# Gated tiles stored as they are, and transposed by the DMA that reloads them

### What does this kernel compute?

```python
    mu = jnp.mean(o, -1, keepdims=True)
    var = jnp.mean(jnp.square(o - mu), -1, keepdims=True)
    o = ((o - mu) * lax.rsqrt(var + LN_EPS)).reshape(B, L, RET_VW) * gn_gain.astype(jnp.float32)
    y = (jax.nn.silu(g.astype(jnp.float32)) * o).astype(x.dtype) @ w_out
...
        xp = _layer_norm(ALPHA * xp + fp, ln_gain[i], ln_bias[i])
```

### What was edited?

The gated tile is stored with the tokens on the partitions, straight from GpSimd's product (four buffers in place of two). The DMA that reloads a chunk for the out-projection transposes it. TensorE's four transposes and VectorE's scaled copy of each step are gone. The channel scale is multiplied once into the 16 row tiles of `w_out` (`fold`, in place, 128x1024 bf16 each) on VectorE, in the last units. The sample rows keep their transposes on TensorE, without the scale.

```diff
-    gscr = nc.dram_tensor("gscr", [16, 128, 16, 128], BF16).ap()
+    gscr = nc.dram_tensor("gscr", [16, 128, 2048], BF16).ap()
...
-        gt = [at(f"gt{i}", a0 + 25088 + 1024 * i, [128, 512], BF16) for i in range(2)]
+        gt = [at(f"gt{i}", a0 + 31232 + 1024 * i, [128, 512], BF16) for i in range(4)]
-        gTo = [at(f"gTo{i}", a0 + 31232 + 1024 * i, [128, 4, 128], BF16) for i in range(4)]
...
 # TensorE
-            def gated(g):
-                pt, free = take(('gT', g), Z)
-                need(free)
-                transposes(Z, gt[g % 2], 4, 128, gT_full, (gt_pool, g + 1))
...
                 for t in range(16):
-                    if k % 8 == 0 and nh == 0 and t % 4 == 0 and k != 8:
+                    if k == 0 and nh == 0 and t % 4 == 0:
+                        need((fold_dve, t + 4))
+                    if k % 8 == 0 and nh == 0 and t % 4 == 0 and k > 8:
                         need(slab_need(s + t // 4))
...
-                        proj(n, order(n)[2 * c + 1], {6: (gT_dve, g - 1)} if g > 1 else {})
+                        proj(n, order(n)[2 * c + 1], {})
...
-                    if g > 0:
-                        gated(g - 1)
...
 # VectorE
-            def gated(g):
-                h = g // 16
-                if g >= 4:
-                    dve.wait_ge(gst[g % 4], 16 * (g // 4))
-                dve.tensor_tensor(gTo[g % 4][:], v3(bankb[Z][:, 0:512], 4),
-                                  gncol[:, h * 4:(h + 1) * 4].unsqueeze(2).to_broadcast([128, 4, 128]), ALU.mult)._wait_ge(gT_full, g + 1).then_inc(gT_dve, 1)
+            def fold(s):
+                w, n = slab_need(s)
+                for t in range(4):
+                    r = row4[s % 6][:, t, :]
+                    if t == 0:
+                        dve.wait_ge(w, n)
+                    dve.tensor_scalar(r, r, gncol[:, 4 * (s - 12) + t:4 * (s - 12) + t + 1], None, ALU.mult).then_inc(fold_dve, 1)
...
                         state(g)
-                    if g > 1:
-                        gated(g - 2)
+                    if n == NU - 1 and c > 0:
+                        fold(11 + c)
+                    if n == NU and c == 0:
+                        fold(15)
...
 # GpSimd
                 pool.wait_ge(sg_act, g + 1)
-                if g >= 2:
-                    pool.wait_ge(gT_full, g - 1)
-                pool.tensor_tensor(gt[g % 2][:], on[g % 2][:], sg[g % 3][:], ALU.mult)._wait_ge(on_act, g + 1).then_inc(gt_pool, 1)
+                if g >= 4:
+                    pool.wait_ge(gst[g % 4], 16 * (g // 4))
+                pool.tensor_tensor(gt[g % 4][:], on[g % 2][:], sg[g % 3][:], ALU.mult)._wait_ge(on_act, g + 1).then_inc(gt_pool, 1)
...
 # SyncE
-                sp.wait_ge(gT_dve, g + 1)
-                sp.dma_start(out=gscr[tc][:, 4 * h:4 * h + 4, :], in_=gTo[g % 4][:]).then_inc(gst[g % 4], 16)
+                sp.wait_ge(gt_pool, g + 1)
+                sp.dma_start(out=gscr[tc][:, 512 * h:512 * h + 512], in_=gt[g % 4][:]).then_inc(gst[g % 4], 16)
...
-                sp.dma_start(out=gTi[tc % 3][:], in_=gscr[tc]).then_inc(gi_ld[tc % 3], 16)
+                sp.dma_start_transpose(out=gTi[tc % 3][:], in_=gscr[tc]).then_inc(gi_ld[tc % 3], 16)
```

More of the change, by code:

```diff
@@ L222, in build_program @@
         po_full = sem("po_full")
-        gT_full = sem("gT_full")
         sp_full = sem("sp_full")
@@ L257, in build_program @@
         mv_dve = sem("mv_dve")
-        gT_dve = sem("gT_dve")
+        fold_dve = sem("fold_dve")
         ss_dve = sem("ss_dve")
@@ L366, in bank_read @@
                 return strn_dve, strn_no[a] + 1
-            done = {'sg': sg_act, 'sc': sc_dve, 'kT': kd_act, 'pu': s_dve, 'su': ss_dve, 'po': on_act, 'gT': gT_dve,
+            done = {'sg': sg_act, 'sc': sc_dve, 'kT': kd_act, 'pu': s_dve, 'su': ss_dve, 'po': on_act,
                     'spos': son_act, 'sp': sp_act, 'sy': sy_dve, 'fl': fl_act, 'set': set_dve}[k]
@@ L616, in tensor_program @@
                 flush(tc - 2)
-                if tc == 4:
-                    gated(NG - 1)
             for hf in range(2):
@@ L943, in sample_gated @@
                 no = strn_no[('g', h)]
-                dve.tensor_tensor(gTs[:, h * 4:(h + 1) * 4, :], v3(bankb[Z][:, 0:4 * NS], 4),
-                                  gncol[:, h * 4:(h + 1) * 4].unsqueeze(2).to_broadcast([128, 4, NS]), ALU.mult)._wait_ge(strn_full, no + 1).then_inc(strn_dve, 1)
+                dve.tensor_copy(gTs[:, h * 4:(h + 1) * 4, :], v3(bankb[Z][:, 0:4 * NS], 4))._wait_ge(strn_full, no + 1).then_inc(strn_dve, 1)
             def residual(k, nh):
@@ L1013, in vector_program @@
             normal(3)
-            gated(NG - 2)
             for tc in range(4, 16):
```

### Where does the old version spend its time?

The page is one execution under the profiler, slowest core; times in us unless marked ns, Lnnn a source line. Parts: engine busy times, 40 slices in busy tenths (PEclk is TensorE's granted clock), DMA queues, the critical chain, the costliest instruction groups (busy, mean ns, idle before and its releaser), DMA issues.

```text
span 1255.2 us, 17214 instructions; the slowest of 8 cores (1240.1 to 1255.2 us)
## 1 busy us (share of the span) xinstructions
PE 1163.7 (93%) x5866; PEld 510.9 (41%) x5866; DVE 775.6 (62%) x1186; ACT 444.9 (35%) x643; POOL 520.9 (41%) x699
## 2 busy tenths in 40 slices
PE   1989999999899999997887999999999999999997
PEld 0333434444344433442333444444444444444443
DVE  0446656666666656663847875755567658555676
ACT  0245545555455545552321233333310233333200
POOL 3345646556365646562322230433332206433322
PEclk9989999999999999998998999999999999999999
DMA  9996585548575677578594449814454682322322
GB/s 158 194 220 196 159 221 148 186 167 184 185 179 189 175 191 180 169 205 209 160 232 167 171 149 179 180 27 77 79 94 155 132 143 53 87 51 53 85 101 103
DMA packets 72088, 188.01 MB, mean 150 GB/s; under 512 B 7088, under 2 KB 15568, under 8 KB 65584
## 3 DMA queue, kind: packets, MB, share of 16 engines
q0 software_dynamic: 8496, 54.66, 26.7%
q1 hardware_dynamic: 46096, 98.69, 25.6%
q10 hardware_dynamic: 17408, 33.56, 7.3%
HBM read 180.53 MB, written 61.01 MB: 192 GB/s over the span
## 4 chain that ended last, share of the span: by engine, by line
PE 78%; DMA 11%; DVE 5%; issue 3%; POOL 2%; ACT 1%; SPq 0%; DVEq 0%; POOLq 0%; ACTq 0%
PE ps L666 17%; PE ps L539 14%; PE ps L423 8%; PE ps L421 7%; PE ps L632 7%; PE ps L434 7%; DMA ss<-sb_stu 4%; DMA sb_slab<-w 3%; DMA sb_R<-x 2%; PE ps L518 2%; PE ps L485 2%; PE ps L472 2%; PE ps L402 2%; PE ps L508 1%; PE ps L468 1%
## 5 line engine op out<-in xcount | busy, mean ns | idle before, releaser
L666 PE MATMUL ps<-sb_XT,sb_slab 128*128 128x512 bf16 x1024 | 232.4, 381 | 2.8 <-ACT sb_gelu L829 2.8
L421 PE MATMUL ps<-sb_XT,sb_slab 128*128 128x512 bf16 x512 | 124.3, 388 | 26.9 <-DMA sb_identb<-ident 26.9
L666 PEld LDWEIGHTS ps<-sb_XT,sb_slab 128*128 128x128 bf16 x1024 | 98.0, 98 | 111.9 <-ACT sb_gelu L829 2.9
L1268 POOL TENSOR_TENSOR sb_YT<-sb_gelu,sb_mixt 128x512 bf16<-128x512 f32 x64 | 81.2, 1268 | 148.1 <-DVE sb_mixt L1088 140.9
L539 PE MATMUL ps<-sb_slab,sb_gTi 128*128 128x512 bf16 x512 | 117.2, 387 | 6.7 <-DMA sb_slab<-w 6.7
L434 PE MATMUL ps<-sb_slab,sb_XT 128*128 128x512 bf16 x512 | 122.7, 383 | 0.0
L423 PE MATMUL ps<-sb_slab,sb_XT 128*128 128x512 bf16 x512 | 121.1, 380 | 0.0
L1177 POOL TENSOR_TENSOR sb_gt<-sb_on,sb_sg 128x512 bf16<-128x512 f32 x64 | 81.0, 1265 | 95.0 <-ACT sb_on L729 94.9
L632 PE MATMUL ps<-sb_slab,sb_XT 128*128 128x512 bf16 x512 | 114.3, 385 | 2.1 <-ACT sb_gvs L813 2.1
L539 PE MATMUL ps<-sb_slab,sb_YT 128*128 128x512 bf16 x512 | 111.4, 379 | 1.7 <-POOL sb_YT L1268 1.7
L724 ACT ACTIVATE sb_s1b<-sb_stu 128x1024 bf16<-128x1024 f32 x64 | 67.6, 1057 | 122.7 <-DVE sb_stu L892 120.9
(11 more groups left out here) (146 smaller groups left out, 1858.9 us busy)
## 6 DMA issues: line engine op xcount, KB each, us to landing
sb_slab<-w POOLq DMA_DIRECT2D x47, 1024.0 KB, 13.7
sb_stu<-st SPq DMA_DIRECT2D x64, 512.0 KB, 4.7
ss<-sb_stu ACTq DMA_DIRECT2D x64, 512.0 KB, 5.0
gscr<-sb_gTo SPq DMA_DIRECT2D x64, 128.0 KB, 4.1
sb_gTi<-gscr SPq DMA_DIRECT2D x16, 512.0 KB, 5.3
sb_R<-x SPq DMA_DIRECT2D x16, 512.0 KB, 5.8
x1scr<-sb_R SPq DMA_DIRECT2D x16, 512.0 KB, 3.0
sb_R<-x1scr SPq DMA_DIRECT2D x16, 512.0 KB, 3.9
```

Source lines behind the costliest of these rows:

```text
L421: ins = pe.matmul(pt, col[s % 6][:, i, k, :], XT[:, b, k, :], start=(k == 0), stop=(k == 7))
L666: ins = pe.matmul(pt, col[sl % 6][:, t, k, :], XT[:, 2 * hf + bl, k, :], start=(k == 0), stop=(k == 7))
L1268: pool.tensor_tensor(YT[:, 4 * u[1] + u[2], 512 * u[3]:512 * u[3] + 512], gelu[q % 3][:], mixt[q % 2][:], ALU.mult).then_inc(yt_pool, 1)
```

### How long did it take before?

| what | before |
|---|---|
| median of 3 runs | 1256.37 us (1253.65 to 1449.73) |
| profiled execution, its own time | 1256.75 us |
| its span, slowest core | 1255.2 us |
| PE busy | 1163.7 us (93%) |
| VectorE (DVE) busy | 775.6 us (62%) |
| GpSimd (POOL) busy | 520.9 us (41%) |
| ScalarE (ACT) busy | 444.9 us (35%) |
| DMA moved | 188.01 MB, mean 150 GB/s |
| chain that ended last | PE 78%, DMA 11%, DVE 5%, issue 3% |

### Did it help?

Change in run time: -0.34%.

The changed kernel takes 1250.15 us (median of 9 runs, 1248.99 to 1343.76) against 1254.47 us for the kernel before (9 runs on the same chip); the ratio is 0.9966, 95% interval 0.9954 to 0.9979. That is 4.3 us less, where 18 were forecast.

The account below looks back on a forecast made before the run. The prediction took TensorE's order to bound the retention stage, and DMA landings and VectorE the mixed stretch from about 557 to 665 us. Its sum was 1256 - 12 - 10 + 4 = 1238 us, range 1216 to 1305.

Parts of the forecast that it names:

- 0.22 us off each retention step, 12 us up to the mixed stretch: Retention stage, bound by TensorE's order: removing four transposes, 0.22 us of PE per step, takes about 12 us off.
- 10 us off in the mixed stretch, since SyncE no longer waits for VectorE: About 557 to 665 us, last retention steps beside first out-projection chunks: gated-tile stores ahead of x loads skip VectorE's scaling; 10 us off.
- 4 us on for the scaling of the last slab: Behind the last weight slab, which TensorE already awaits for 6.7 us: the last four VectorE row scalings add about 4 us.
- Up to some 7 us the reload is hidden: Out-projection: three buffers run ahead of chunks taking PE about 7.4 us, hiding each transposing reload up to some 7 us.
- The way to the other side: Out-projection: small-piece transposing loads hold DMA engines 10 us or more, x loads queue; about 1298 us; slower by over 2%: 0.32.

### Why was the prediction right or wrong?

The forecast was 1238 us, the kernel took 1250.15 us against 1254.47: the direction was right, the size four times too large. The forecast took 12 us off for TensorE's transposes and 10 us off for the stretch in which the last retention steps run beside the first out-projection chunks, and put 4 us on for scaling the weight rows. The main cause of the 14 us that are missing is the 10 us: they did not come at all. From the first residual of out-projection chunk 4 to that of chunk 6 the kernel takes 25.9 us before and 26.1 after, and TensorE is idle for 9.4 and 9.5 us of it (mean over 8 cores of the profiled executions). Besides, the transposes gave 8.9 us up to step 56 and not 12, and 2.4 us of this went to the scaling at a place where no cost was named. In TensorE's whole account 13.6 us of work went, and 6.9 us came back as idle time and 4.0 us (an estimate from the busy time at half the clock) as time at the lower clock.

**"0.22 us off each retention step, 12 us up to the mixed stretch": right for a step, mis-sized for the stage.** Every step without another wait fell from 7.98 to 7.76 us. With the four transposes put back on TensorE alone a step took 7.98 us again, and the cores lay 4.2 us above the kernel before (1250.0 against 1245.8 us). The stage as a whole gained 8.9 us. 0.7 us of the shortfall was there before the first step, which began at 53.25 us and not at 52.53; the profiled kernels differ by up to 1.6 us there, so it is not laid to the change. Most of the rest is the clock. At step 14 TensorE waits 2.6 us for VectorE's rotary products in both kernels; before, 2 of 8 cores then showed a granted clock of one half for 3.4 us, after, 7 of 8. The two steps from 14 to 16 take 24.04 us without such a fall and 25.67 us with one before, 23.59 and 25.23 after: 0.45 us won by the transposes, 1.64 us lost to a fall. Two steps from step 46 on, behind another such wait, 5 of 8 cores have the fall and not 4, which moves the median core by another 1.0 us. PE's timeline of core 1 at step 14, before and then after:

```profile
184.72 1.89 PE L485 MATMUL ps<-sb_slab,sb_XTs 128*16 128x512 bf16 x8 [2.60 <-DVE sb_ropet L879]
186.54 1.90 PE L421 MATMUL ps<-sb_XT,sb_slab 128*128 128x512 bf16 x8
```

```profile
178.28 2.38 PE L478 MATMUL ps<-sb_slab,sb_XTs 128*16 128x512 bf16 x8 [2.60 <-DVE sb_ropet L870]
180.59 3.05 PE L419 MATMUL ps<-sb_XT,sb_slab 128*128 128x512 bf16 x8
```

Eight matmuls that took 1.90 us take 3.05. The granted clock in the windows of this core after (columns: busy us and instructions of each engine, then clock, DMA share, GB/s) is 0.95 and 0.70; before, it was 1.00 throughout.

```profile
175.00:180.00 5.00, 2.40 (x11) 0.77 (x9) 3.23 (x8) 0.59 (x1) 0.00 (x0) 0.95 0.79 217
180.00:185.00 5.00, 5.00 (x20) 1.89 (x19) 1.18 (x2) 1.68 (x3) 0.00 (x0) 0.70 0.53 169
```

The Trainium skill, page "TensorE: Matmul & The Clock Gate", section "Part 1: The HAM clock gate", names the two levels, 1.2 and 2.4 GHz, and says "the default state is throttled, and activity releases the throttle"; the trace has two levels too, full and half, and a fall behind a wait. In the changed kernel and four variants of it without the transposes 35 of 40 cores had the fall at this step, in the two kernels with them 3 of 12 (8 cores of the kernel before and 4 with the transposes put back). At the like waits of steps 30 and 46 it is 16 and 27 of 40 against 5 and 5 of 12. So at step 14 the fall goes with the change, elsewhere hardly or not; why is not shown.

**"10 us off in the mixed stretch, since SyncE no longer waits for VectorE": this is the step that failed.** The prediction saw that the load of x for chunk 5 was issued right behind VectorE's scaled copy, and took this wait for what made chunk 5 late. The wait did go, but SyncE wasn't free: a transposing load holds its queue while it is issued, 3.5 us in the median of one core and 9.27 us at this place, against 0.33 us for a plain one. And the time of issue was not what counted. On each core, counted from chunk 4's first residual, means over 8 cores in us:

| kernel | x issued | x landed | x landed behind the slab | chunk 6's first residual | TensorE idle |
|---|---|---|---|---|---|
| before | 9.3 | 19.4 | 11.0 | 25.9 | 9.4 |
| changed | 11.2 | 19.6 | 11.4 | 26.1 | 9.5 |
| changed, reload a plain copy | 4.9 | 20.1 | 10.5 | 26.6 | 9.0 |
| changed, x issued ahead of the reload | 0.0 | 10.8 | 1.7 | 22.8 | 4.7 |

In the first three kernels the load of x lands 10 to 11 us behind the slab of weights that GpSimd loads just before, whether SyncE waited for VectorE, for the issue of a transposing load or for neither: between the two stand the reload, two stores and three loads of constants (1.06 MB) in SyncE's order. Only where the load of x was moved ahead of all these did it land 8.8 us sooner, and even then chunk 6 gained 3.4 us and not 10, as TensorE then waited up to 5.6 us for the reload. That kernel took 1246.69 us against 1252.62 for the kernel before on its chip (ratio 0.9947, interval 0.9929 to 0.9965, which meets the changed kernel's). The same order stands in the kernel before, so this gain is probably to be had without the change; no run shows it.

**"4 us on for the scaling of the last slab": 1.0 us there, and 2.4 us where no cost was named.** Behind the last slab the four scalings took 1.69 us, and that step lost 1.0 us, which is within what profiled kernels with the same scaling differ by there (1.9 us). But those of the three slabs before stand in VectorE's order ahead of work that TensorE needs. Those of the first two slabs last 3.49 us each, where the scaled copy that they replace had been 0.68, so the step to 58 lost 2.0 us and the next 0.5. With the scalings left out, steps 56 to 60 took 31.03 us in place of 34.37, and TensorE's idle time there fell from 2.6 us to nothing. The prediction priced these twelve scalings at nothing; with 3.49 us more, VectorE sets the length of such a step. That the sum put on 4 us and some 3.4 were lost is luck: the price stood at another place.

**"Up to some 7 us the reload is hidden": right for TensorE.** The reload lands after 6.4 us in place of 5.2 (medians of the 8 cores' medians), and TensorE waits for it at most 0.6 us on any core. The Trainium skill, page "VectorE: DVE Perf Modes", section "The three transpose paths", puts the transposing path at about 90% of DMA bandwidth. Here it is about half, and the measurement decides: a transposing load is 2048 packets of 256 B at a mean of 24.5 ns, 3.1 us of all 16 DMA engines, the plain one 128 packets of 4 KB at 202 to 210 ns, 1.6 to 1.7 us.

**The way to the other side**, DMA engines held for 10 us and more by small pieces, did not come: the pieces are small, but those 3.1 us are far less than the 7.4 us of a chunk. Its other half, loads of x that queue behind the reload, is there in the kernel before as well: the load of x lands 11.0 us behind the slab before and 11.4 after.

**What stays open.** None of the four kernels changed from this one is clear of its ratio of 0.9966 (0.9954 to 0.9979): without the scalings 0.9957 (0.9941 to 0.9973), with a plain reload 0.9954 (0.9938 to 0.9970), with both 0.9954 (0.9941 to 0.9966), with x ahead of the reload 0.9947 (0.9929 to 0.9965). The differences are 1 to 2.4 us with an uncertainty of about 2, and the changed kernel was not timed beside them, so all are compared by way of the kernel before. With the scalings and the transposition both left out TensorE's idle time is 1.6 us above the kernel before and not 6.9. The mean of the core spans is then 7.3 us below the kernel before on the same chip, and it is 4.2 us above it with the transposes put back on TensorE. But the metric is the slowest core: the time lies 7.5 us above the mean span there and 6.5 us in the kernel before. So the cost of the scaling is shown in its steps, and that the 10 us did not come is shown in chunks 4 to 6; how much of the metric each is worth is not settled to better than 2 us. The profiled executions also differ where their programs don't: up to chunk 4 the kernel with x moved ahead runs the same program as the changed one and is 3.7 us earlier. What the transposing reload costs ahead of chunk 4 is therefore not shown.

### What carries over to other kernels?

Work taken off TensorE is worth its time only where TensorE has no wait soon after it: read the next two waits of that stage first, and expect some of the gain back as idle time and as lower clock. A wait that ends last ahead of a DMA's issue is not yet what makes its data late: add up what was issued ahead of it and has not landed, and put urgent loads first in their queue. An issue 6 us earlier brought nothing here, a place further ahead brought 8.8 us. Work moved "into an idle engine" has to fit into the step in which it is placed, beside what GpSimd does in that step, and not only into the engine's share of the whole run.

### What did the hardware show?

One VectorE scaling of 128x1024 bf16 by a column in SBUF takes 0.48 us with GpSimd idle (the last slab, 4 of them in 1.69 us) and 0.64 to 1.49 us in the first two groups, beside GpSimd's tensor operations. Timelines of the changed kernel, VectorE and then GpSimd:

```profile
543.70 3.49 DVE L892 TENSOR_SCALAR sb_slab<-sb_slab,sb_gncol 128x1024 bf16<-128x1024 bf16 x4
```

```profile
544.01 1.44 POOL L1147 TENSOR_TENSOR sb_qT<-sb_ropet,sb_ropet 128x512 bf16<-128x512 f32 x1
545.42 0.85 POOL L1156 TENSOR_TENSOR sb_qs<-sb_qT,sb_cross 128x256 bf16<-128x256 bf16 x1
546.25 0.64 POOL L1163 TENSOR_SCALAR sb_kmb<-sb_qkb,sb_dk 16x256 bf16<-16x256 bf16 x1
```

In the first two groups of four the second scaling, the one that falls into the 1.44 us of L1147, is the one of 1.49 us; GpSimd's operation is 1.27 us in the median. The Trainium skill, page "SBUF — State Buffer", section "Who interferes with whom", says that VectorE in a mode with two ports and GpSimd share a port pair, and that whoever comes second "fully blocks"; the stretched durations on both sides agree.

A transposing load of 512 KB holds the issuing queue for 2.1 us at the least and for up to 10.6 us while other loads are in flight (a plain one for 0.32 to 2.5 us, over all profiled kernels). In the changed kernel the hold of 9.27 us ended at 644.3 us, just when the load of a slab landed (644.2), and on all 8 cores the hold at this place ended 0.1 to 0.5 us behind that landing.

Transfers issued by SyncE from 622 to 660 us land in the order in which they were issued (the kernel before, the changed one and four variants, all 8 cores, no exception), and behind the slab that was issued before them: with the plain reload on the slowest core the slab lands at 639.4 us, the reload at 641.3, the constants at 644.5, 645.7 and 647.3, and x at 648.5.

Eight cores with the same program differ by a fall of the clock at the same place, and in the kernels before and after the cost from step 14 to 16 is the same to the hundredth: 1.63 or 1.64 us for a fall of 3.4 us.
